# Sixty-four bytes of padding ahead of the activation tiles of a three-layer transformer kernel

## The diff under test

A tile of 16 float32 columns (64 bytes of each partition) that nothing reads or writes is allocated behind `scale_rows`. Everything that is allocated later moves up by 64 bytes: `h` and all tiles of the scopes behind it. The rings, `x`, `squares`, the tables and the small tiles up to `scale_rows` stay where they are. No instruction is added, taken away or moved.

```diff
         norm_diag = sb("norm_diag", NT * P)
         scale_rows = sb("scale_rows", T)[:, :]
+        sb("align", 16)
         banks = [ctx.enter_context(nc.psum_tensor(f"bank{i}", [P, BANK], F32)) for i in range(8)]
```

## The program it belongs to

```python
# first block
h = rmsnorm(x, norm_mix_g[l])      # attention with a window beside an mLSTM mixer
x = x + mix(h @ w_in[l]) @ w_out[l]
x = x + cross_attention(rmsnorm(x, norm_xattn_g[l]), rmsnorm(mem, norm_mem_g[l]),
                        wq_x[l], wkv_x[l], wo_x[l])
hf = rmsnorm(x, norm_ffn_g[l])
u = hf @ w_up[l]
g = causal_depthwise_conv(u[..., :D_FF], conv_ffn_w[l], conv_ffn_b[l])
x = x + (jax.nn.silu(g) * u[..., D_FF:]) @ w_down[l]
# second block: i = 0 is a conformer convolution, i = 1 a sparse attention
h = rmsnorm_2(x, norm_mix[i])
y = conformer_conv_module(h, ...) if i == 0 else nsa_attention(h, ...)
x = x + y
x = x + swiglu_ffn(rmsnorm_2(x, norm_ffn[i]), ffn_w_in[i], ffn_w_out[i])
```

## Baseline

| | before |
|---|---|
| median of 3 runs | 1177.0 us |
| lowest to highest | 1173.73 to 1178.77 us |
| the profiled execution's own time | 1179.83 us |
| its span in the trace | 1178.0 us |
| TensorE matmul busy | 1133.4 us (96%), 8998 matmuls |
| TensorE weight load busy | 1088.4 us (92%) |
| VectorE busy | 792.8 us (67%) |
| ScalarE busy | 570.8 us (48%) |
| GpSimd busy | 157.1 us (13%) |
| chain that ended last | PE 80%, DVE 15%, ACT 2%, issue 1%, DMA 1% |
| granted TensorE clock, mean of the span | 0.973 |

### Profiler output for the unedited kernel

How to read it: one execution, slowest core, us unless ns; L and a number is a source line. 1 busy time by engine, 2 the same in 40 slices (tenths; PEclk the granted TensorE clock), 3 DMA queues, 4 the chain that set the end, 5 groups by cost and what they waited for, 6 DMA issues and landing times.

```text
span 1178.0 us, 21157 instructions
## 1 busy us (share of the span) xinstructions
PE 1133.4 (96%) x8998; PEld 1088.4 (92%) x8998; DVE 792.8 (67%) x1245; ACT 570.8 (48%) x994; POOL 157.1 (13%) x109
## 2 busy tenths in 40 slices
PE   7999999899999999997699999999999999999998
PEld 6889899899999999986699999999998779999998
DVE  4788556848988655999567666564757765766653
ACT  5557345535444455446455444444326655545432
POOL 3334201010000003865110000011000001000000
PEclk9999999999999998998699999998989999999999
DMA  9333334414554564222035553565422002655452
GB/s 360 139 129 120 132 143 163 160 71 169 196 209 158 172 214 172 73 72 75 33 108 211 183 200 128 196 240 213 146 103 107 2 1 108 215 187 196 130 193 84
DMA packets 27311, 174.10 MB, mean 148 GB/s; under 512 B 3024, under 2 KB 3536, under 8 KB 11088
## 3 DMA queue, kind: packets, MB, share of 16 engines
q1 hardware_dynamic: 26928, 168.55, 40.3%
q10 hardware_dynamic: 288, 4.19, 0.9%
HBM read 171.68 MB, written 1.05 MB: 147 GB/s over the span
## 4 chain that ended last, share of the span: by engine, by line
PE 80%; DVE 15%; ACT 2%; issue 1%; DMA 1%; SPq 0%; ACTq 0%; DVEq 0%
PE bank L480 79%; DVE conv L1434 5%; DVE low_ring L1087 3%; PE bank L899 1%; DMA w<-in_cmp_w 1%; DVE nsa_small L1604 1%; ACT high_ring L1894 1%; DVE mqk L1181 1%; DVE nsa_w L1630 0%; DVE u L1454 0%; ACT nsa_w L2167 0%; DVE kc L1228 0%; DVE conv L1437 0%; DVE norm_diag L1112 0%; DVE x L1422 0%
## 5 line engine op out<-in xcount | busy, mean ns | idle before, releaser
L1894 ACT ACTIVATE high_ring<-raw_ring 128x1024 fp32r<-128x1024 f32 (+2 forms) x346 | 318.8, 969 | 377.6 <-PE bank L480 373.6
L480 PE MATMUL bank<-h_hi,high_ring 128*128 128x256 f32 (+1 forms) x1584 | 448.5, 283 | 8.1 <-DVE h_lo L1107 8.1
L480 PE MATMUL bank<-h_lo,high_ring 128*128 128x256 f32 (+1 forms) x1584 | 444.4, 281 | 0.0
L480 PE MATMUL bank<-h_hi,low_ring 128*128 128x256 f32 (+1 forms) x1584 | 444.1, 280 | 0.0
L1087 DVE TENSOR_TENSOR low_ring<-raw_ring,high_ring 128x1024 fp32r<-128x1024 f32 (+3 forms) x319 | 352.6, 1144 | 118.5 <-ACT high_ring L1894 118.3
L480 PEld LDWEIGHTS bank<-h_hi,high_ring 128*128 128x128 f32 (+1 forms) x1584 | 302.3, 191 | 10.3 <-issue 7.1
L480 PEld LDWEIGHTS bank<-h_lo,high_ring 128*128 128x128 f32 (+1 forms) x1584 | 302.6, 191 | 0.5 <-issue 0.2
L480 PEld LDWEIGHTS bank<-h_hi,low_ring 128*128 128x128 f32 (+1 forms) x1584 | 302.6, 191 | 0.3
L480 PE MATMUL bank<-hidden_hi,high_ring 128*128 128x256 f32 x528 | 145.7, 276 | 0.0
L480 PE MATMUL bank<-hidden_lo,high_ring 128*128 128x256 f32 x528 | 145.7, 276 | 0.0
L480 PE MATMUL bank<-hidden_hi,low_ring 128*128 128x256 f32 x528 | 145.7, 276 | 0.0
(11 more groups left out here) (297 smaller groups left out, 1642.3 us busy)
## 6 DMA issues: line engine op xcount, KB each, us to landing
raw_ring<-in_ffn_in SPq DMA_DIRECT2D x44, 1024.0 KB, 4.8
raw_ring<-in_w_up SPq DMA_DIRECT2D x22, 1024.0 KB, 4.8
raw_ring<-in_ffn_out SPq DMA_DIRECT2D x32, 704.0 KB, 4.0
raw_ring<-in_w_in SPq DMA_DIRECT2D x11, 1024.0 KB, 8.0
raw_ring<-in_w_down SPq DMA_DIRECT2D x16, 704.0 KB, 4.1
raw_ring<-in_nsa_in SPq DMA_DIRECT2D x10, 1024.0 KB, 7.0
raw_ring<-in_wkv_x SPq DMA_DIRECT2D x8, 1024.0 KB, 4.8
raw_ring<-in_conv_in SPq DMA_DIRECT2D x8, 1024.0 KB, 4.9
```

What stands on the lines that cost most here:

```text
L480: return pe.matmul(out, lhs, rhs, start=start, stop=stop, skip_group_check=True)
L1894: act.activation(hi[:, ks, :], raw[:, ks, :], ACT.Copy).then_inc(S["weights_hi"], 1)
```

## A guess before measuring

It took TensorE to bound the kernel. From 1177.0 us, split linear layers would lose 16 us and conv_act gain 0.4 us; it forecast 1189 us, range 1147 to 1211 us, without showing how the terms reach 1189.

## On the chip

The kernel now needs 3.2% more time.

The kernel takes 1216.43 us after the change (median of 5 runs, 1214.07 to 1218.81), against 1177.0 us before (5 runs, 1173.73 to 1184.62). The ratio is 1.0321, with a 95% interval of 1.0291 to 1.0351: slower by about 38 us (the two medians differ by 39.4 us). The profiled execution of after took 1215.1 us, with a span of 1213.3 us, 35.3 us more than before.

The account below looks back on a forecast made before the run.

Parts of the forecast that it names:

- the loss of a matmul: Split linear layers other than conv_act: about 0.0022 us lost per matmul if alignment sets conv_act apart.
- The main case: Split linear layers: alignment costs 7,400 matmuls 0.0022 us each, 16 us in all.
- something else than alignment: Feed-forward: 0.1128 us at cat's offset shows another factor, perhaps the phase between weight loads and matmuls, is worth more.
- this case: Feed-forward stages also fall to 0.120 us: some 5,000 matmuls lose 0.007 us, 35 us more or less.
- The rival: Feed-forward: aligned reads save 0.006 us on about 6,500 matmuls, ending at 1138 us; faster by over 0.5% had chance 0.30.
- conv_act's own gain: conv_act stage: moving off the multiple of 128 gains 192 x 0.0022 = 0.4 us.

## Review

### Why the prediction was wrong

The main cause of the 38 us: TensorE loads the weights of one matmul while the activation tile of another streams (of the 1178.0 us before, matmuls are shown as busy for 1133.4 us and weight loads for 1088.4 us), and the time between two matmuls depends on how far apart the two operands lie in a partition. The padding of 64 bytes set the distance from the weight rings to the activation tiles from 192 to 0 modulo 256, and the matmuls of the feed-forward went from 0.1133 to 0.1200 us each (529 and 500 start in 60 us). With the same padding and the weight rings moved so that the distance is 192 again, the kernel took 1177.41 us, a ratio of 0.9993 (0.9968 to 1.0018) to the kernel before. With no padding and the rings moved so that the distance is 0, it took 1215.62 us. That the activations are aligned is neither good nor bad.

The direction was right. The prediction read from the trace of before that one stage, that of `conv_act` (the conformer convolution's activation), where activations and weights both began on multiples of 128, was the slowest at 0.120 us a matmul, and forecast slower from it. In the changed kernel the other split linear layers run at just that rate, and conv_act, moved off, runs at 0.113 us. In part that was luck: conv_act lay 128 bytes from its weights modulo 256, and the padding set the other tiles at 0. The runs show that both give 0.120 us, but the trace of before had no stage at 0.

What failed is one term of the sum, the loss of a matmul. The main case took 0.0022 us, the difference between conv_act's 0.120 us and the 0.118 us of `cat` and `xo` (the activations of two short linear layers), and applied it to all 7,400 matmuls: 16 us, which makes 1193 us; the forecast of 1189 us lies a little below it, and the prediction does not say why. The feed-forward lost 0.0067 us a matmul, 3 x 1,511 x 0.0067 = 30 us. That 0.118 us was not the rate of the layout either: with the padding in and the distance of 192 kept, cat took 0.1134 us. The reason behind the small size was the step that the feed-forward's 0.1128 us comes from "something else than alignment" that is worth more. It does hang on more than the distance modulo 128, but the change took it away all the same: pairs of a linear layer (weights loaded, activation streaming) showed 0.113 us only where the distance is 64 modulo 128, and at a distance of 0 or 128 modulo 256 they stayed at 0.1185 to 0.120 us. The prediction named this case, all stages at 0.120 us and 35 us lost, and did not make it the forecast; its range ended at 1211 us, 5 us short. The 0.1128 us itself is 60 us over 532 matmuls, a count that takes in three that the window cuts; the starts give 0.1133 us, which changes little.

A rate that a stage already shows under the conditions of after is the rate to forecast for after. The difference of that stage to two short stages was not the thing to carry over.

The rival, that the offset costs the feed-forward matmuls a further piece of a read and that alignment brings them to 0.1067 us, was the wrong way round: with activations and weights both aligned they have 0.120 us, and no kernel here shows a long stretch of them under 0.113 us.

conv_act's own gain was forecast as 0.4 us and is 192 x 0.0066 = 1.3 us, by the same mis-sized term. VectorE and ScalarE show nothing, as forecast: their busy times went from 792.8 to 791.0 us and from 570.8 to 570.4 us. In the last 4 us of the last feed-forward block no other engine and no DMA is at work, and the matmuls still start 0.1133 us apart before and 0.1200 us after, so it is not their traffic that slows TensorE.

Two pages of the Trainium skill bear on this. The Trainium skill, page "TensorE: Matmul & The Clock Gate", section "Step-by-step: what each phase is for", says that the moving operand and the weight load have read ports of their own, and that loading the next weights does not take read bandwidth from the running matmul. The traces do not bear out that the two run without regard to each other: the distance between the operands alone moves a matmul between 0.1133 and 0.1200 us. Whether bandwidth is what is lost, no run here shows. The Trainium skill, page "SBUF — State Buffer", section "Who interferes with whom", names the port pair shared by VectorE and GpSimd as the only point of contention; here TensorE's rate differs between two layouts (0.1133 and 0.1200 us) while VectorE, ScalarE and GpSimd are idle.

What stays open: that the two reads of TensorE collide is a reading of these numbers and not shown, as no run took the weight load away by itself. Also open is what chooses between 0.1133 and 0.1178 us at a distance of 64 modulo 128. A stage keeps one of the two rates over hundreds of matmuls, up to 1,511 in a row. Where the rate changes, the row is broken: by other matmuls, by the passage from a token tile (activation loaded, weights streaming) to a pair, or by a pause of 0.2 to 0.5 us alone. cat had 0.1178 us in the kernel before and 0.1134 us with padding and the distance kept, both at 192; at 64 it had 0.1133 us with the padding in and the rings off by 64 bytes, and 0.1178 us with the rings moved by 128 bytes. In the feed-forward the two kernels with 192 (1177.0 and 1177.41 us) both had the fast rate, and the two with 64 (1201.21 and 1201.54 us) the slow one.

### What to carry to other kernels

Where TensorE is bound by back-to-back matmuls that each load new weights, the places of the moving and the stationary operand in a partition are a pair to be chosen together: of the five distances that the feed-forward had here (0, 32, 64, 192 and 224 bytes modulo 256) 192 was the best (0.1133 us a matmul of 256 columns) and 0 the worst (0.1200 us), 3.2% of the whole time. A tile that is added, dropped or reordered ahead of others can shift that distance, so a small change of layout is to be followed by a look at the time between two starts in a dense stage. Aligning the activation tiles by itself was worth nothing here (1177.41 us, a ratio of 0.9993).

### What the runs showed that was not expected

- The distance counts with a period longer than 128 bytes. Moving the rings by 128 bytes, with all offsets modulo 128 kept, cost 24 us (1201.54 us). 64 and 192 modulo 256 differ, while 0 and 128 both gave 0.120 us (the feed-forward after the change, and conv_act before it).
- It is not symmetric. At 32 and at 224 bytes modulo 256, which are 32 to either side of 0, the feed-forward has 0.1167 to 0.1179 us and 0.1184 us a matmul (1198.83 and 1205.72 us in one execution each).
- In token tiles, where activation and weights change places, the distance seems to count from the loaded to the streaming operand as well: in the kernel before, weights stream 64 bytes (modulo 256) past the loaded `h`, and most of those stretches start their matmuls 0.1178 us apart, although the pairs of the feed-forward have 0.1133 us. With the pairs at 64, and so the token tiles at 192, the token tiles were mixed, some at 0.1133 and some at 0.1178 us.
- The rates fit whole numbers of cycles over a triple of matmuls at 2.4 GHz: 0.1133, 0.1178 and 0.1200 us are 816, 848 and 864 cycles for three, 48, 80 and 96 more than 3 x 256. These three excesses are multiples of 16 cycles; why is not shown.
